# Latent attention: the order in which the next head's queries, new keys and cached keys are projected and taken out

**Trace summary.** The page is one execution under the profiler, slowest core; times in us unless marked ns, Lnnn a source line. Parts: engine busy times, 40 slices in busy tenths (PEclk is TensorE's granted clock), DMA queues, the critical chain, the costliest instruction groups (busy, mean ns, idle before and its releaser), DMA issues.

```text
span 2635.1 us, 43559 instructions
## 1 busy us (share of the span) xinstructions
PE 2492.9 (95%) x17804; PEld 2375.0 (90%) x17804; DVE 1624.0 (62%) x2511; ACT 916.6 (35%) x1702; POOL 1011.9 (38%) x532
## 2 busy tenths in 40 slices
PE   7999999999999999999998999999999999999996
PEld 7779889988998989999997898899899888999996
DVE  5871465365574787677678615635645648876766
ACT  4443122244334343333244421223443343433331
POOL 3113223212433258677321142232224332677761
PEclk9999999999999999999999999999999999999998
DMA  3112112223222223222221121122232222222221
GB/s 140 51 33 96 61 50 85 76 79 97 81 69 92 85 80 105 82 88 97 85 80 43 44 97 49 51 92 75 84 102 74 73 86 96 77 89 91 94 86 75
DMA packets 67268, 210.01 MB, mean 80 GB/s; under 512 B 8112, under 2 KB 16176, under 8 KB 67072
## 3 DMA queue, kind: packets, MB, share of 16 engines
q10 hardware_dynamic: 46656, 169.89, 19.4%
q1 hardware_dynamic: 20416, 37.34, 4.1%
HBM read 191.45 MB, written 15.75 MB: 79 GB/s over the span
## 4 chain that ended last, share of the span: by engine, by line
PE 78%; DVE 14%; DVEq 4%; issue 1%; ACT 1%; DMA 1%; SPq 0%; ACTq 0%
PE job L467 37%; PE job L856 14%; PE job L804 6%; PE aside L536 4%; PE scores L516 3%; PE scores L804 3%; PE job L481 3%; PE scores L394 2%; DVE rstd L1420 2%; PE aside L526 2%; PE aside L804 1%; DVE rstd L1428 1%; PE job L497 1%; DVE q L1431 1%; DVEq L1495 1%
## 5 line engine op out<-in xcount | busy, mean ns | idle before, releaser
L467 PE MATMUL job<-arena,w_hi 128*128 128x288 f32 (+1 forms) x5536 | 1023.0, 306 | 12.2 <-DVE q L1689 5.3
L898 POOL TENSOR_TENSOR w_lo<-raw,w_hi 128x1024 fp32r<-128x1024 f32 x204 | 505.1, 2476 | 1356.6 <-ACT w_hi L925 1356.6
L467 PEld LDWEIGHTS job<-arena,w_hi 128*128 128x128 f32 x5536 | 825.2, 190 | 48.7 <-issue 24.4
L467 PE MATMUL job<-arena,w_lo 128*128 128x288 f32 (+1 forms) x2768 | 604.5, 296 | 0.0
L467 PEld LDWEIGHTS job<-arena,w_lo 128*128 128x128 f32 x2768 | 452.2, 190 | 0.0
L856 PE MATMUL job<-arena,w_hi 128*128 128x288 f32 x2048 | 363.0, 300 | 17.1 <-DVE tmp L1887 7.3
L925 ACT ACTIVATE w_hi<-raw 128x1024 fp32r<-128x1024 f32 x204 | 215.0, 1054 | 423.8 <-PE job L467 245.4
L856 PEld LDWEIGHTS job<-arena,w_hi 128*128 128x128 f32 x2048 | 305.5, 192 | 23.2 <-issue 16.5
L856 PE MATMUL job<-arena,w_lo 128*128 128x288 f32 x1024 | 221.6, 298 | 0.0
L904 POOL TENSOR_TENSOR w_lo<-w_sums,w_hi 128x512 fp32r<-128x512 f32 x112 | 182.4, 1637 | 85.3 <-ACT w_hi L939 84.5
L904 POOL TENSOR_TENSOR w_lo<-prob,w_hi 128x512 fp32r<-128x512 f32 x106 | 161.2, 1533 | 81.3 <-ACT w_hi L939 81.3
(11 more groups left out here) (230 smaller groups left out, 3957.9 us busy)
## 6 DMA issues: line engine op xcount, KB each, us to landing
raw<-in_w ACTq DMA_DIRECT2D x264, 512.0 KB, 3.4
prob<-in_w ACTq DMA_DIRECT2D x60, 512.0 KB, 3.4
x_spill<-x SPq DMA_DIRECT2D x8, 576.0 KB, 2.8
x<-x_spill SPq DMA_DIRECT2D x8, 576.0 KB, 5.7
bias<-in_bias SPq DMA_DIRECT2D x16, 256.0 KB, 2.7
x<-in_x SPq DMA_DIRECT2D x4, 576.0 KB, 8.4
cs<-in_rope SPq DMA_DIRECT2D x4, 576.0 KB, 3.6
out_o_bandk<-k SPq DMA_DIRECT2D x8, 288.0 KB, 3.2
```

The source lines that it names most:

```text
L467: mm = pe.matmul(ps[0:m, po:po + nn], w[:, c:c + m], x[:, k, so:so + nn], start=(k == 0 and w is w_hi and x is hl[0]), stop=(k == kt - 1 a ...
L898: nc.gpsimd.tensor_tensor(w_lo[:, c:c + D], RAWS[u % RAW], w_hi[:, c:c + D].bitcast(F32), ALU.subtract).then_inc(lo_done, 1)
```

**Old kernel.**

| what | value |
|---|---|
| median of 3 runs | 2639.43 us |
| the profiled execution, own time | 2636.85 us |
| its span | 2635.1 us |
| granted clock of TensorE, mean | 0.986 |
| TensorE busy | 2492.9 us, 95% |
| VectorE busy | 1624.0 us, 62% |
| ScalarE busy | 916.6 us, 35% |
| GpSimd busy | 1011.9 us, 38% |
| chain that ended last, TensorE | 78% of the span |
| chain that ended last, VectorE | 14% of the span |

**Reference program.**

```python
q_a = jnp.einsum('bsr,rhd->bshd', rms_norm(zq, P['g_mla_q'][l]), P['w_mla_uq'][l])      # rank 384 -> 64 + 32
q_nope, q_pe = q_a[..., :MLA_NOPE], rope(q_a[..., MLA_NOPE:], pos)
ckv = rms_norm(zkv, P['g_mla_kv'][l])                                                   # rank 256
ckv_all = jnp.concatenate([c_ckv, ckv], axis=1)          # the sample's keys: cached, then its own
kv = jnp.einsum('bkr,rhd->bkhd', ckv_all, P['w_mla_ukv'][l])
k_nope, v_a = kv[..., :MLA_NOPE], kv[..., MLA_NOPE:]
s = (jnp.einsum('bqhd,bkhd->bhqk', q_nope, k_nope)
     + jnp.einsum('bqhd,bkd->bhqk', q_pe, k_pe)).astype(jnp.float32) * MLA_SCALE
p = jax.nn.softmax(jnp.where(mask, s, NEG_INF), axis=-1)
o = jnp.einsum('bhqk,bkhd->bqhd', p, v)
```

**Patch.** The queries become the first job of a next head, the new keys and values the second, the cached ones the third, on TensorE and on VectorE alike. The places of the pieces and of the take-outs stay. `turn_values` now waits for every job of the head ahead of it; with the queries in third place it could leave the last job out. Head 0, which is made ahead of the loop, keeps its order.

```diff
@@ TensorE, pieces_mla, heads 1 to 7
                     else:
+                        yield from project_by_k(s, QR, ZQ_HL)
+                        yield
                         yield from project_by_k(s, CR, CKV_HL, at_col=QR * P)
                         yield
                         yield from project_by_k(s, CR, CKV_HL, **past)
                         yield
-                        yield from project_by_k(s, QR, ZQ_HL)
-                        yield
-                    turn_values(V_TOKENS + [(NT, P, 4), (NT + P, P, 5), (SEQ, P, 6)], but=min(h, 1))
+                    turn_values(V_TOKENS + [(NT, P, 4), (NT + P, P, 5), (SEQ, P, 6)])
@@ VectorE, steps_mla
                     steps = [new_keys_values, past_keys_values, queries, values]
-                    return [steps[i] for i in (1, 2, 0, 3)] if h == 0 else steps
+                    return [steps[i] for i in ((2, 0, 1, 3) if h else (1, 2, 0, 3))]
```

**Predicted.** TensorE was taken as the limit, idling 1.5 us a head, at most about 21 us over 14 heads; most is given back, leaving 0.2 to 0.5 us a head, 3 to 7 us: 2634 us, 2621 to 2644 (8 in 10).

**Outcome.** The kernel needs nearly the same time, 0.29% more.

| what | before | after |
|---|---|---|
| median of 20 runs each | 2639.36 us | 2647.52 us |
| lowest to highest | 2631.89 to 2646.09 us | 2640.31 to 2652.2 us |
| ratio to the kernel before, 95% interval | | 1.0029 [1.0021, 1.0037] |
| the profiled execution, own time (span) | 2636.85 us (2635.1) | 2645.92 us (2644.1) |

The changed kernel is slower by 8.2 us, 0.3%: small, but clear of its interval, and on the other side of what was forecast.

The account below looks back on a forecast made before the run.

Parts of the forecast that it names:

- idles 1.5 us a head: Latent attention: TensorE waits 7.6 us for the queries' take-out and 3.1 for output splits, each over 7 heads.
- The queries take VectorE three operations of 0.75 us, 2.34 us.: Queries' take-out on VectorE, 122.92 to 125.26 us: the 2.34 us come two items earlier; the last take-out is 1.5 us shorter.
- VectorE has the same sum of take-outs to finish.: Before the next head's scores, VectorE must finish the same total of take-outs as before; work is only reordered.
- Three things give most of it back.: Per head: late queries' take-out, delayed first output split and transposes behind the last take-out return most of the 1.5 us.
- The late start: Queries reach PSUM only after three full steps, so their take-out starts about 0.7 us after VectorE is ready.
- three of 0.35 us together: Third gap on TensorE: it holds six matmuls where it held three, given as 0.35 us together.
- The later split: The longer second take-out on VectorE delays the first output split, for which the next weighing waits.
- The transposes: Seven transposes of the values, 0.93 us, wait for the last take-out, ahead of the next scores, which start 0.2 us later.
- the sum of 0.2 to 0.5 us a head: Followed through one head, the weighing gains 0.2 to 0.5 us; times 14 this is 3 to 7 us.
- The strongest way to slower: The split and the transposes wait in full, losing 0.5 us a head, 2646 us; slower had chance 0.06.
- within 0.5% of the old time: Whole kernel: chance 0.77 of a time within 0.5%, against 0.17 for faster by over 0.5% and 0.06 for slower.

**Why the prediction was wrong.**

**The main cause.** Bringing the queries' take-out ahead slid its last operation, an addition with both operands in SBUF, under GpSimd's 2.4 us subtraction of the weight split. The addition went from 0.75 to 2.10 us in every head but the first two of a layer (in the second, the take-out's opening copy went from 0.46 to 1.47 instead), and TensorE waited for what stands behind it. The proof is that the changed kernel with only that subtraction held back to a later moment, all work in place, took 2626.02 us against 2647.52. So the collision costs about 20 us (21.5 by these medians, 19.5 by the ratios to the kernel before), and without it the new order is 12 to 15 us faster than the old one instead of 8 us slower. That the hold does nothing else is shown by the old order, which took 2641.20 us with it and 2640.93 without. The reverse shows the cause too: in the old order, the subtraction moved onto the same addition made it 1.5 to 1.6 us long in most heads and the kernel 1.05% slower.

**What bounds the kernel, and the ceiling.** The prediction said that TensorE is the limit and idles 1.5 us a head, behind the queries' take-out and the output split. Right: with the subtraction held back, the new order's heads repeat every 13.84 us instead of 14.76, so 0.92 us a head came back. Over both layers the heads' stage (from head 0's last query addition to GpSimd's first subtraction behind the heads) takes 14.4 us less: 118.04 and 117.87 us instead of 125.19 and 125.10. A part of that is TensorE's clock: before, it fell once in the heads of each layer (0.65 granted between 94 and 98 us in the first), and not at all in the new order with the subtraction held back.

**"The queries take VectorE three operations of 0.75 us, 2.34 us."** This is the step that failed. These 2.34 us, read where the queries' take-out stood, were moved two items earlier unchanged, as if a duration belonged to the operation alone. It depends also on what GpSimd does at that moment: 2.10 us instead of 0.75 for the last of the three, while the two that read PSUM stayed at 0.75 and 0.76. The warning stood in the trace before: a normalisation of 128x256 that takes 0.35 us alone took 1.26 to 1.42 in six heads of each layer, with a subtraction running over it. The first job of a head, once projected, also lets ScalarE round the next weights, and the subtraction follows that rounding, so it runs over or right behind the first take-out in either order. The old first take-out, of the new keys, reads PSUM in both of its operations, and it kept its 0.75 and 0.74 us also where the subtraction ran over it.

**"VectorE has the same sum of take-outs to finish."** The take-outs had 1.35 us more a head to finish. VectorE as a whole gained less: the normalisation gave back 0.9 to 1.1 us in the same heads, and VectorE's busy time in the stage rose only from 94.8 to 97.7 us. What counts is the place: in the changed kernel the long addition holds the queries' PSUM slot (TensorE waits 0.80 us for it before the cached keys) and delays the output split (0.97 us of wait at the weighing, where the same kernel with the subtraction held back has 0.69).

**"Three things give most of it back."** These were a late start of the queries' take-out, a later first output split, and the transposes of the values, now ahead of the next scores. They were mis-sized even without the collision, as the new order with the subtraction held back shows. The late start is real: VectorE waits 0.75 us there for the third full step of the queries, where 0.7 was forecast (though its "three of 0.35 us together" is only their share of the chain; the timeline before has these three matmuls from 115.97 to 116.57, 0.60 us). The later split is real too: TensorE waits for splits 4.9 us over the first layer's heads instead of 3.1. The transposes do stand behind the cached keys. But the sum of 0.2 to 0.5 us a head added up printed durations, and neighbouring instructions overlap. Counted from the first normalisation of the head, the new order with the subtraction held back has the cached keys out at 8.3 us, where the prediction had 8.6; the next scores start 0.82 us after the transposes, which are printed as 0.99; and the weighing starts 0.23 us after the scores. So the weighing begins at 9.44 us, where it began at 10.26 before: 0.8 us gained, not 0.2 to 0.5.

**The strongest way to slower** was given as the split and the transposes waiting in full, at 2646 us. The measured 2647.52 us came near it by another way. The split's wait did grow in the changed kernel, from 3.1 to 6.6 us over eight heads, but 4.9 of these stand without the collision too, where the kernel is faster than before; the transposes' wait was 0.7 us over three heads of the eight. That the change stayed within 0.5% of the old time, which was given 0.77, is luck as well: 12 to 15 us gained by the order and about 20 lost by the collision nearly cancel.

**How the two engines meet.** In every case here in which the subtraction was running first, the addition ended 0.61 to 0.62 us after it, in the changed kernel and in the old order with the subtraction moved onto it alike, and the normalisation ended 0.15 us after it. The take-outs and maxima from PSUM kept their 0.75 and 0.67 us beneath it. The Trainium skill, on its page "SBUF — State Buffer" under "Who interferes with whom", says that VectorE and GpSimd share a pair of SBUF ports, which is an exclusive lock. By that section a VectorE instruction with two SBUF inputs contends with a GpSimd instruction that reads SBUF, and one in a two-port mode contends as well; whoever issues first blocks the other for its whole instruction. It also says that a VectorE instruction with at most one SBUF input, outside those modes, does not contend. The traces agree, with the numbers above.

**What stays open.** In the profiled pair the heads' stages explain 4.3 of 9.1 us. Another 1.5 us were lost ahead of the heads (the granted clock was 0.91 from 50 to 70 us, against 1.00 before) and 2.2 between 794 and 862 us (0.97 against 1.00); nothing was changed there. The old order with the subtraction held back shows the same two falls (0.92 and 0.97), and outside the heads' stages it took 2390.0 us, the changed kernel 2389.5 and the kernel before 2384.8. So this part is not peculiar to the new order; the execution of the kernel before that was profiled had fewer such falls. Why the medians still differ by 8.2 us, about 4 more than the stages, no run here tells. It does not touch the main cause: between the changed kernel and the same kernel with the subtraction held back the two stages alone differ by 18.65 us.

**What to carry to other kernels.**

Before moving VectorE operations, ask of each whether both of its inputs lie in SBUF, or whether it copies or scales from SBUF to SBUF, and look what GpSimd does at the new place; a duration from the trace holds only beside its neighbours. Where one operation has two very different durations in one trace, look for the GpSimd instruction over the long ones: they say where not to put a chain that matters. A background job on GpSimd with slack can be tied by a wait to a stretch in which VectorE reads PSUM; here one such wait, in the new order, turned 8 us lost into 12 to 15 gained.

**What the runs showed of the hardware.**

- An addition over only 32 partitions was held up by a subtraction over 128: 0.75 us became 2.10, until 0.6 us after GpSimd's end. A copy of only 4 partitions went from 0.46 to 1.47 us. GpSimd's own time hardly moved: 2.37 to 2.39 us in the heads of the kernels before and after, 2.35 to 2.36 with only PSUM reads beneath it. Where VectorE's copy of the mask rows began first (at 90.88 us, in the old order with the subtraction moved onto the queries' take-out), the copy kept its 0.46 us and the subtraction, begun at 91.00, took 2.55.
- The same collision cost nothing on one operation (removing it from the old order: ratio 1.0005) and about 20 us on another a few operations away.
- TensorE's granted clock made 0.7 us more of waiting a head expensive. In the old order with the subtraction on the queries' take-out, TensorE waited 12.8 us for the queries over seven heads instead of 7.6, and the stage grew from 125.2 to 138.7 us. The granted clock was about 0.6 in the 4 us behind each of these waits (1.80 us long in the head shown) and 0.91 over the stage, which had 0.99 before. The new order with the subtraction held back had 1.00 through the heads' stages of both layers.
